# Key projections between other stick-breaking heads, row norms per half row and row tile, value projections inside the cross softmax

## The chip, the cores and the metric

The kernel runs on one core of one Trainium2 chip. The metric is the device time of one execution in microseconds. The five engines of the core (TensorE for matmuls, VectorE, ScalarE, GpSimd, SyncE) each work through their own program in order and wait for each other on semaphores. In the rows TensorE is PE, its weight loads PEld, VectorE is DVE, ScalarE is ACT.

## The reference

A decoder trunk of two layers, 256 rows of 1024 channels, everything in float32. Cut to what matters here:

```python
for i in range(DEPTH):                                   # DEPTH = 2
    proj = rms_norm(h, mix_norm_w[i]) @ w_in[i]
    y_a = s5_mixer(u_ssm, ...)                           # state space group, ends in a GLU
    y_b = retention_mixer(r_q, r_k, r_v, r_g, ...)       # 4 heads
    y_c = stick_breaking_mixer(s_q, s_k, s_v)            # 8 heads of 64 channels
    y = concatenate([rms_norm(y_a, ga), y_b, rms_norm(y_c, gc)])   # 256 + 256 + 512 channels
    h = h + y @ w_out[i]
    hn = rms_norm(h, cross_norm_w[i])
    k, v = split(mem_n @ w_cross_kv[i])                  # mem_n: 256 normed memory rows
    h = h + (softmax(q(hn) @ k.T / 16) @ v) @ w_cross_o[i]         # 4 heads of 256 channels
    hn = rms_norm(h, ffn_norm_w[i])
    h = h + (swiglu(hn) if i % 2 == 0 else top_2_of_8_experts(hn))
return rms_norm(h, final_norm_w)
```

`rms_norm(x, w)` is `x * rsqrt(mean(x*x) + 1e-6) * w`. In a stick-breaking head, z = q k^T, log_fail = log_sigmoid(-z) below the diagonal, and the weights are exp(log_sigmoid(z) + the sum of log_fail over the later keys).

## The kernel before, in words

The work of each engine is written out by hand, in order. The 256 rows are two row tiles t of 128. Weights stream through a ring of 11 slots of 512 KB. SyncE loads them in the order of `plan_jobs`, and each load waits until the job 11 places earlier has been read. Results land in eight PSUM banks. `plan_banks` says in advance which bank holds what, and a product that takes a bank (`claim`) waits until the engine that empties it has done so.

One layer runs on TensorE like this:

1. Norm of h: ScalarE squares whole rows of 1024 with a running sum (L1294), then Ln and Exp over both tiles (L1296, L1298). VectorE multiplies the rows (L1600). TensorE turns them, bank by bank, 16 transposes (L757). VectorE multiplies with the norm weights (`scaled_transposes`, L1612).
2. The projections of w_in (L862, L782, L768).
3. `key_part(l, 0)`: the keys of the memory for cross attention, part 0 of four (L782, 32 instructions in the trace; a half part is 16). They depend on nothing in the layer but their weights.
4. The stick-breaking loop, steps 0 to 10. In step s TensorE does the scores of head s (`sz`, L916 and L918), the running sums of head s-1 (`sc`, L926 to L928), in steps 0 to 3 the scores of a retention head (`rs`, L896 and L897), in steps 1 to 4 the output of the retention head before (L904 to L906), and from step 3 on the output of head s-3 (`so`, L945 and L947). Between `sz` and `sc` of one head stand three ACT operations (L1386, L1388, L1390: abs, exp, ln) and two DVE operations (L1861, L1864). Between `sc` and `so` stand one of DVE (L1854) and one of ACT (L1394). In layer 0 the DVE also does the last quarter of the state scan inside this loop (steps 5, 6, 7: `scan_in`, `scan_run`, `scan_out`), and in both layers the norm of the retention output (steps 4 and 6). `FILLERS` names the steps at whose end a half key part is computed: steps 5, 6, 7, 8.
5. `ybT` (L960), the state output `y` (L970), key part 3, the GLU product (L979), `v(0,0)`, the column sums `ssa` and `ssc` for the norms of y_a and y_c (L988), `v(0,1)`, then the product with w_out (L768), then `v(1,0)` and `v(1,1)`. A `v` is a quarter of the values of the memory (L800, 16 instructions in the trace). They too need nothing but weights. After the GLU product of layer 0 ScalarE issues the loads of the next layer's state weights (`load_ssm`, L1272 to L1277) before it squares for `ssa` (L1424).
6. Norm of h for cross attention, the q product, in which x and w are split in a high and a low part (L745 to L747), four softmax heads (scores L1030, transposes L1040, output L1047), the o product.
7. Norm of h, then the dense part (layer 0) or router and experts (layer 1, about half of all the time).

For the split products ScalarE rounds x to the high part (L1454, L1514) and VectorE forms the low part, both from xT, which VectorE wrote.

## Time and profile before

| | |
|---|---|
| Time, median of 3 runs (lowest to highest) | 1675.89 us (1673.59 to 1676.22) |
| The profiled execution | 1674.72 us, of which the span of the trace is 1672.8 us |
| TensorE busy, share of the span | 1580.8 us, 94% |
| VectorE, ScalarE | 1131.7 us (68%), 852.2 us (51%) |
| Chain that ended last, by engine | PE 91%, ACT 3%, DVE 3% |

Read it as a program on one engine: the chain of work that ended last lies on TensorE for 91% of the span. The rest is spread over short waits. The times in the rows are microseconds from the start of the span. A busy TensorE can be slow: the granted clock (PEclk, 1.00 is 2.4 GHz, 0.50 is 1.2 GHz) says at which of its two levels it worked.

Two views appear below. A row of the view in order of time gives start, length, engine, line, operation, the tile written and those read, shape, and how many; in brackets stands how long the engine was idle before it and whom it waited for. A row of the view by stretches gives the stretch, its length, then for PE, PEld, DVE, ACT and GpSimd the busy time with the number of instructions in brackets, then PEclk, the share of the DMA engines and GB/s.

### The profile page before, as it was taken

To read this page: it belongs to the slowest core of one execution; us is meant where nothing else is said; L and a number is where in the kernel's file an instruction comes from. 1 tells how busy PE (TensorE), PEld (TensorE's weight loads), DVE (VectorE), ACT (ScalarE), POOL (GpSimd) and SP (SyncE) were. 2 spreads that over 40 slices of the span, in tenths; PEclk is the share of its full clock that TensorE was granted. 3 is DMA by queue.
4 is the path that set the end of the run, shared out by engine and by line. 5 is a ranking of instruction groups with operands and counts; after the bars stand their busy time and mean duration, and the time that the engine had idled before them with its cause. 6 is when DMAs were issued, how large, how long until landed. Compare 5 with 4: busy or idle time off the path is not lost.

```text
span 1672.8 us, 22969 instructions
## 1 busy us (share of the span) xinstructions
PE 1580.8 (94%) x6945; PEld 1227.2 (73%) x6945; DVE 1131.7 (68%) x1534; ACT 852.2 (51%) x1180; POOL 56.3 (3%) x70
## 2 busy tenths in 40 slices
PE   7999997899997989997879999999999999999995
PEld 6667556688886657657768788787887878788784
DVE  5936133656544923133379999998989989999995
ACT  4223224444442112224257777776777767777774
POOL 0000000075000000000000000000000000000000
PEclk9987999899998997999789999999999999999998
DMA  8421442466651421342259999999999999999992
GB/s 286 158 76 51 150 155 77 133 202 184 193 173 58 158 94 50 126 151 89 88 178 366 315 364 370 313 366 319 366 359 325 373 307 366 318 365 370 326 366 103
DMA packets 288253, 384.20 MB, mean 230 GB/s; under 512 B 25499, under 2 KB 231067, under 8 KB 288027
## 3 DMA queue, kind: packets, MB, share of 16 engines
q1 hardware_dynamic: 283430, 381.87, 68.3%
q10 hardware_dynamic: 4724, 1.23, 0.3%
q8 instruction: 36, 0.59, 0.1%
q14 instruction: 63, 0.51, 0.1%
HBM read 381.98 MB, written 1.05 MB: 229 GB/s over the span
## 4 chain that ended last, share of the span: by engine, by line
PE 91%; ACT 3%; DVE 3%; issue 1%; SPq 1%; DMA 0%; ACTq 0%; DVEq 0%
PE ps L745 20%; PE ps L747 20%; PE ps L746 19%; PE ps L768 8%; PE ps L782 7%; PE ps L800 3%; PE ps L1161 2%; PE ps L1211 2%; PE ps L1200 1%; PE ps L1047 1%; PE ps L926 1%; PE ps L916 1%; PE ps L945 1%; PE ps L1030 1%; DVE w_lo L2105 1%
## 5 line engine op out<-in xcount | busy, mean ns | idle before, releaser
L2105 DVE TENSOR_TENSOR w_lo<-ring,w_hi 128x1024 fp32r<-128x1024 f32 x528 | 626.4, 1221 | 68.0 <-ACT w_hi L1542 68.0
L1542 ACT CAST w_hi<-ring 128x1024 fp32r<-128x1024 f32 x528 | 519.7, 1048 | 11.6 <-PE ps L747 11.4
L745 PE MATMUL ps<-w_hi,x_hi 128*128 128x512 f32 x944 | 380.5, 403 | 3.0 <-issue 1.5
L747 PE MATMUL ps<-w_lo,x_hi 128*128 128x512 f32 x944 | 369.8, 392 | 0.0
L746 PE MATMUL ps<-w_hi,x_lo 128*128 128x512 f32 x880 | 343.9, 391 | 0.0
L745 PEld LDWEIGHTS ps<-w_hi,x_hi 128*128 128x128 f32 x944 | 178.6, 189 | 41.5 <-issue 5.7
L747 PEld LDWEIGHTS ps<-w_lo,x_hi 128*128 128x128 f32 x944 | 178.0, 189 | 38.0
L746 PEld LDWEIGHTS ps<-w_hi,x_lo 128*128 128x128 f32 x880 | 166.0, 189 | 33.7 <-issue 1.7
L745 PE MATMUL ps<-w_hi,h_hi 128*128 128x512 f32 x440 | 173.8, 395 | 4.9 <-DVE h_lo L2098 4.9
L747 PE MATMUL ps<-w_lo,h_hi 128*128 128x512 f32 x440 | 173.1, 393 | 0.0
L746 PE MATMUL ps<-w_hi,h_lo 128*128 128x512 f32 x440 | 172.1, 391 | 0.0
L1988 DVE TENSOR_TENSOR w_lo<-ring,w_hi 128x1024 fp32r<-128x1024 f32 x66 | 89.1, 1380 | 77.7 <-ACT w_hi L1507 77.7
L745 PEld LDWEIGHTS ps<-w_hi,h_hi 128*128 128x128 f32 x440 | 83.2, 189 | 24.8 <-issue 5.0
L1531 ACT ACTIVATE zone_s<-ps 128x256 f32<-128x256 f32 x88 | 33.9, 385 | 125.7 <-PE ps L747 125.7
L747 PEld LDWEIGHTS ps<-w_lo,h_hi 128*128 128x128 f32 x440 | 83.2, 189 | 17.7
L746 PEld LDWEIGHTS ps<-w_hi,h_lo 128*128 128x128 f32 x440 | 83.2, 189 | 16.9
L768 PE MATMUL ps<-ring,xT 128*128 128x512 f32 x192 | 82.7, 592 | 0.0
L1912 DVE TENSOR_TENSOR w_lo<-ring,w_hi 128x1024 fp32r<-128x1024 f32 x32 | 39.0, 1225 | 51.1 <-ACT w_hi L1443 50.9
L1443 ACT CAST w_hi<-ring 128x1024 fp32r<-128x1024 f32 x32 | 33.6, 1048 | 72.0 <-PE ps L747 47.8
L768 PEld LDWEIGHTS ps<-ring,xT 128*128 128x128 f32 x192 | 36.5, 190 | 45.1 <-issue 45.0
L1535 ACT CAST h_hi<-ps 128x256 fp32r<-128x256 f32 x88 | 32.7, 372 | 71.3 <-PE ps L1200 71.3
L1507 ACT CAST w_hi<-ring 128x1024 fp32r<-128x1024 f32 x66 | 65.0, 1054 | 2.5 <-PE ps L747 2.5
(267 smaller groups left out, 1812.0 us busy)
## 6 DMA issues: line engine op xcount, KB each, us to landing
ring<-in_w_expert_gu SPq DMA_DIRECT2D x704, 256.0 KB, 6.2
ring<-in_w_expert_down SPq DMA_DIRECT2D x176, 512.0 KB, 7.7
ring<-in_w_in SPq DMA_DIRECT2D x44, 512.0 KB, 5.5
ring<-in_w_dense_gu SPq DMA_DIRECT2D x88, 256.0 KB, 3.2
ring<-in_w_cross_kv SPq DMA_DIRECT2D x32, 512.0 KB, 3.7
ring<-in_w_dense_down SPq DMA_DIRECT2D x22, 512.0 KB, 4.7
ring<-in_w_out SPq DMA_DIRECT2D x16, 512.0 KB, 6.2
ring<-in_w_cross_q SPq DMA_DIRECT2D x16, 512.0 KB, 3.5
```

What stands on the lines that cost most here:

```text
L745: nc.tensor.matmul(dst, x, w, start=first, stop=False, skip_group_check=True)
L746: nc.tensor.matmul(dst, x_rest, w, start=False, stop=False, skip_group_check=True)
L747: return nc.tensor.matmul(dst, x, w_rest, start=False, stop=last, skip_group_check=True)
L768: mm = nc.tensor.matmul(banks[t], lhs[:, kk, t * P:(t + 1) * P], w[:, k, :], start=(kk == 0), stop=(kk == KC - 1))
L782: mm = nc.tensor.matmul(bk[:, cc * 256:cc * 256 + 256], ws[kk // 2][:, kk % 2, m:m + P], rhs[:, kk, :], start=(kk == 0), stop=(kk == KC - 1))
L800: mm = nc.tensor.matmul(bk, memT[:, kk, t * P:(t + 1) * P], w[:, kk % 2, :], start=(kk == 0), stop=(kk == KC - 1))
L1507: nc.scalar.copy(w_hi[:, i % STAGES, :], slot_of(n)).then_inc(s["hi_ready"], 1)
L1531: nc.scalar.activation(sg[:, j % 2], bank(("egu", r, j))[:, 0:256], ACT.Silu).then_inc(s["sg_ready"], 1)
L1542: nc.scalar.copy(w_hi[:, i % STAGES, :], slot_of(BASE + i)).then_inc(s["hi_ready"], 1)
L1912: v.tensor_tensor(w_rest, slot_of(job_no[attn_jobs[m]]), w.bitcast(F32), ALU.subtract).then_inc(s["attn_w_lo"], 1)
L1988: v.tensor_tensor(w_lo[:, i % STAGES, :], slot_of(job_no[dense_jobs[i]]), w_hi[:, i % STAGES, :].bitcast(F32), ALU.subtract).then_inc(s["l ...
L2105: v.tensor_tensor(w_lo[:, i % STAGES, :], slot_of(BASE + i), w_hi[:, i % STAGES, :].bitcast(F32), ALU.subtract).then_inc(s["lo_ready"], 1)
```

## The change: what it does

- `FILLERS`: half key parts stand at the end of steps 0, 1, 3 and 5 of the stick-breaking loop instead of steps 5 to 8. Before the loop only the first half of part 0 is left. The second half of part 2 comes after the GLU product. All retention scores use bank 0.
- `ssc` and the ACT and DVE work that belongs to it come directly after `y`, ahead of key part 3. The table load for gelu moves behind it.
- `v(0,0)` and `v(0,1)` move behind the product with w_out. `v(1,0)` and `v(1,1)` move into the softmax heads 1 and 2.
- The product with w_out takes its eighths of the depth in the order 1, 2, 3, 0, and waits for y_a only ahead of the last. The loads follow the same order, and the loads of kv part 3 come after those of q.
- Norms inside the layers: ScalarE squares half rows of 512 as each half of h is complete, adds the first sum through the bias of Ln, and gives each row tile its own Ln and Exp. VectorE scales tile by tile, and TensorE turns tile 0 first, with all four banks claimed. The norms of x, of mem and of the end go by row tile.
- For the split products ScalarE writes the high part and VectorE the low part straight from the PSUM bank (`scaled_by_column`, `transposed_lo`). For the mix and ffn norms of layer 1 ScalarE scales banks 1 and 3 and VectorE banks 0 and 2.

```diff
-FILLERS = {5: (1, 0), 6: (1, 1), 7: (2, 0), 8: (2, 1)}
+FILLERS = {0: (0, 1), 1: (1, 0), 3: (1, 1), 5: (2, 0)}
+KQ = {"out": (1, 2, 3, 0)}
...
-        jobs.extend([(name, l, cb, kq) for kq in range(4)])
+        jobs.extend([(name, l, cb, kq) for kq in KQ.get(name, range(4))])
...
-        for name, cbs in (("kv", (0, 1, 2)), ("out", (0, 1)), ("kv", (3,)), ("q", (0, 1)), ("o", (0, 1))):
+        for name, cbs in (("kv", (0, 1)), ("out", (0, 1)), ("kv", (2,)), ("q", (0, 1)), ("kv", (3,)), ("o", (0, 1))):
...
-                use(h % 2, "rs", l, h)
+                use(0, "rs", l, h)
...
-            def transposes_of_rows(l, which, src):
-
-                for i in range(4):
-                    bk = claim("normT", l, which, i)
-                    for cc in range(2):
-                        for t in range(TT):
+            def transposes_of_rows(l, which, src, m):
+
+                banks = [claim("normT", l, which, i) for i in range(4)]
+                for t in range(TT):
+                    pe.wait_ge(s["hs_ready"], 2 * m + t + 1)
+                    for i in range(4):
+                        for cc in range(2):
                             o = cc * 256 + t * P
                             ch = 2 * i + cc
-                            mm = nc.tensor.transpose(bk[:, o:o + P], src[:, t, ch * P:(ch + 1) * P], ident)
-                    done(mm, "normT", l, which, i)
+                            mm = nc.tensor.transpose(banks[i][:, o:o + P], src[:, t, ch * P:(ch + 1) * P], ident)
+                        if t == TT - 1:
+                            done(mm, "normT", l, which, i)
...
+                    if name == "out" and cb == 0 and kq == order[-1]:
+                        pe.wait_ge(s["ya_T"], l + 1)
...
-                key_part(l, 0)
+                key_part(l, 0, (0,))
...
+                column_sums("ssc", "sqc_ready", sq_c, 4)
                 key_part(l, 3)
                 pe.wait_ge(s["gelu_ready"], l + 1)
                 bk = claim("glu", l)
...
-                value_part(l, 0, 0)
...
-                value_part(l, 0, 1)
-                pe.wait_ge(s["ya_T"], l + 1)
+                key_part(l, 2, (1,))
+                column_sums("ssa", "sqa_ready", sq_a, 2)
                 wait_taken(pe, "ybT", l)
                 pe.wait_ge(s["yc_T"], l + 1)
                 for cb in range(2):
                     rows_product([("out", l, cb, t) for t in range(TT)], yT, "out", l, cb)
                 for t in range(TT):
-                    value_part(l, 1, t)
...
+                    value_part(l, 0, t)
...
                 for hd in range(CH):
                     cross_scores(hd)
+                    if hd in (1, 2):
+                        value_part(l, 1, hd - 1)
+                    if hd == 3:
+                        all_taken(("v", l, 1, 0), ("v", l, 1, 1))
                     if hd:
                         cross_out(hd - 1)
...
+                for t, k in ((0, 0), (0, 1), (1, 0), (1, 1)) if after == "down" else ((0, 0), (1, 0), (0, 1), (1, 1)):
+                    if after == "down":
+                        wait_taken(act, "down", 2 * t + k)
+                    else:
+                        wait_taken(act, after, l, k, t)
+                    part = stat[:, o + 2 * k + t:o + 2 * k + t + 1]
+                    ch.do(nc.scalar.activation(sqj[:, 0:512], src[:, t, 512 * k:512 * k + 512], ACT.Square, accum_out=part))
+                    ch.settle()
+                    if k == 0:
+                        ch.do(nc.scalar.activation(stat[:, o + 4 + t:o + 5 + t], part, ACT.Identity, bias=eps[:, 0:1], scale=1.0 / D))
+                    else:
+                        rstd(t, part, stat[:, o + 4 + t:o + 5 + t])
+
+            def scaled_by_column(l, which, i, dst, weight, wl, then):
+
+                wait_filled(act, "normT", l, which, i)
+                for cc in range(2):
+                    ch_ = 2 * i + cc
+                    ins = nc.scalar.mul(dst[:, ch_, :], bank(("normT", l, which, i))[:, 256 * cc:256 * cc + 256], col(weight, wl, ch_))
+                    if cc:
+                        ins.then_inc(then, 1)
+                    else:
+                        ch.do(ins)
...
+            def transposed_lo(l, which, weight, wl, hi):
+
+                for i in range(4):
+                    wait_filled(dve, "normT", l, which, i)
+                    dve.wait_ge(s[hi[0]], hi[1] + i + 1)
...
+                dve.wait_ge(s["rstdc"], l + 1)
+                for cc in range(4):
+                    ch.do(v.scalar_tensor_tensor(out=yT[:, 4 + cc, :], in0=yT[:, 4 + cc, :], scalar=col("gain", l, 4 + cc), in1=rstd_c,
+                                                 op0=ALU.mult, op1=ALU.mult))
...
+                key_rows(2)
```

What the change does to the order on TensorE is best seen in its program. Three places follow, the same in both layers. A line gives the source line of its own file, the operation, the tile written and those read, columns of one instruction and how many. Before, the start of the stick-breaking loop: the whole of key part 0 (L782), then `sz` (L916, L918), `rs` (L896, L897), the next `sz`, `sc` (L926 to L928).

```order
L782 MATMUL ps<-memT,ring 128x256 x16
L916 MATMUL ps<-zone_s 128x256
L918 MATMUL ps<-zone_s 128x128
L896 MATMUL ps<-ckv 128x256
L897 MATMUL ps<-ckv 128x128
L916 MATMUL ps<-zone_s 128x256
L918 MATMUL ps<-zone_s 128x128
L926 MATMUL ps<-xT,consts 128x256
```

The same place in the changed program, where key parts are L788, `sz` L920 and L922, `rs` L900 and L901, and `sc` L930.

```order
L788 MATMUL ps<-memT,ring 128x256 x8
L920 MATMUL ps<-zone_s 128x256
L922 MATMUL ps<-zone_s 128x128
L900 MATMUL ps<-ckv 128x256
L901 MATMUL ps<-ckv 128x128
L788 MATMUL ps<-memT,ring 128x256 x8
L920 MATMUL ps<-zone_s 128x256
L922 MATMUL ps<-zone_s 128x128
L930 MATMUL ps<-xT,consts 128x256
```

Half of key part 0 now lies between the first scores and the first running sums. Further on, the same half parts lie at the ends of steps 1, 3 and 5, and none in steps 6 to 10.

Before, the stretch after the loop, from `ybT` (L960) to the transposes for the cross norm (L757), with the values as L800 and the column sums as L988.

```order
L960 MATMUL ps<-consts,ckv 128x128 x4
L970 MATMUL ps<-zone_b,zone_s 32x256 x16
L782 MATMUL ps<-memT,ring 128x256 x16
L979 MATMUL ps<-zone_b,wglu 128x256 x4
L800 MATMUL ps<-ring,memT 128x512 x8
L988 MATMUL ps<-zone_b,consts 128x256 x6
L800 MATMUL ps<-ring,memT 128x512 x8
L768 MATMUL ps<-ring,yT 128x512 x32
L800 MATMUL ps<-ring,memT 128x512 x16
L757 MATMUL ps<-consts,hs 128x128 x16
```

The same stretch in the changed program, where column sums are L982, the GLU product L991, the product with w_out L774, values L806 and transposes L759.

```order
L964 MATMUL ps<-consts,ckv 128x128 x4
L974 MATMUL ps<-zone_b,zone_s 32x256 x16
L982 MATMUL ps<-zone_b,consts 128x256 x4
L788 MATMUL ps<-memT,ring 128x256 x16
L991 MATMUL ps<-zone_b,wglu 128x256 x4
L788 MATMUL ps<-memT,ring 128x256 x8
L982 MATMUL ps<-zone_b,consts 128x256 x2
L774 MATMUL ps<-ring,yT 128x512 x32
L806 MATMUL ps<-ring,memT 128x512 x16
L759 MATMUL ps<-consts,hs 128x128 x16
```

Four quarters of values stood here and two are left. The column sums are apart, and between the GLU product and the second of them there is half a key part.

The softmax heads in the changed program: scores are L1032, transposes L1042, outputs L1049, and the values L806 are new.

```order
L1032 MATMUL ps<-ckv,hs 128x256 x8
L806 MATMUL ps<-ring,memT 128x512 x8
L1042 MATMUL ps<-consts,zone_b 128x128 x4
L1049 MATMUL ps<-zone_b,ckv 128x256 x4
L1032 MATMUL ps<-ckv,hs 128x256 x4
L806 MATMUL ps<-ring,memT 128x512 x8
L1042 MATMUL ps<-consts,zone_b 128x128 x4
```

The two quarters stand between the scores of heads 1 and 2 and the transposes of heads 0 and 1.

## Rows read from the trace of the kernel before

**Rows 1.** The page, its first line.

```profile
span 1672.8 us, 22969 instructions
```

**Rows 2.** Stretches: key part 0 and loop (layer 1, 0), loop's end to q product (1, 0).

```profile
610.07:673.02 62.95, 60.55 (x248) 47.81 (x248) 21.49 (x42) 18.20 (x37) 0.00 (x0) 0.78 0.11 34
100.46:166.33 65.87, 63.48 (x250) 49.88 (x249) 32.34 (x58) 20.39 (x40) 0.00 (x0) 0.74 0.12 40
673.02:745.71 72.69, 70.67 (x235) 37.46 (x233) 15.48 (x27) 18.07 (x28) 0.00 (x0) 1.00 0.38 127
166.33:241.43 75.10, 70.93 (x234) 37.38 (x233) 15.46 (x27) 17.95 (x28) 0.00 (x0) 1.00 0.41 131
```

**Rows 3.** Stretches: the low clock inside the loop, layer 1 and layer 0.

```profile
623.18:649.50 26.32, 26.32 (x82) 20.53 (x82) 10.56 (x23) 7.88 (x17) 0.00 (x0) 0.50 0.00 1
111.54:145.20 33.66, 33.66 (x100) 25.91 (x101) 15.53 (x32) 8.40 (x19) 0.00 (x0) 0.50 0.00 0
```

**Rows 4.** PE in order of time, loop of layer 1.

```profile
621.23 0.67 PE L926 MATMUL ps<-xT,consts 128*128 128x256 f32 x2 [2.40 <-DVE xT L1864]
...
629.80 0.69 PE L904 MATMUL ps<-ckv 128*128 128x64 f32 x2
...
631.27 1.22 PE L916 MATMUL ps<-zone_s 64*128 64x256 f32 x2
...
654.16 0.70 PE L916 MATMUL ps<-zone_s 64*128 64x256 f32 x2
...
655.01 0.70 PE L926 MATMUL ps<-xT,consts 128*128 128x256 f32 x2
...
656.09 0.65 PE L945 MATMUL ps<-xT,zone_s 128*64 128x256 f32 x2
...
656.88 3.72 PE L782 MATMUL ps<-memT,ring 128*128 128x256 f32 x16
...
660.53 0.70 PE L916 MATMUL ps<-zone_s 64*128 64x256 f32 x2
```

**Rows 5.** Stretches of layer 0: the DVE's scan_in, scan_run, scan_out inside the loop.

```profile
142.70:147.15 4.45, 4.45 (x15) 3.76 (x16) 4.18 (x7) 0.00 (x0) 0.00 (x0) 0.73 0.00 0
152.60:155.60 3.00, 3.00 (x17) 2.33 (x15) 2.80 (x5) 0.72 (x2) 0.00 (x0) 1.00 0.15 31
157.60:162.05 4.45, 4.45 (x24) 3.64 (x23) 4.15 (x7) 0.00 (x0) 0.00 (x0) 1.00 0.92 336
```

**Rows 6.** ACT and PE in order of time after the loop of layer 0.

```profile
168.97 1.06 ACT L1411 ACTIVATE zone_b<-yT 128x1024 f32<-128x1024 f32 x1 [1.93 <-PE ps L970]
...
177.56 7.03 PE L800 MATMUL ps<-ring,memT 128*128 128x512 f32 x16
...
186.05 0.63 ACT L1424 ACTIVATE zone_b<-zone_b 128x512 f32<-128x512 f32 x1 [6.40 <-issue]
...
186.74 2.86 PE L988 MATMUL ps<-zone_b,consts 128*128 128x256 f32 x12 [2.15 <-ACT zone_b L1424]
```

**Rows 7.** PE in order of time: softmax heads and q product of layer 0.

```profile
271.31 0.66 PE L1040 MATMUL ps<-consts,zone_b 128*128 128x128 f32 x4 [1.85 <-DVE zone_b L1948]
...
287.91 0.66 PE L1040 MATMUL ps<-consts,zone_b 128*128 128x128 f32 x4 [3.61 <-DVE zone_b L1948]
```

**Rows 8.** PE in order of time: the first key part inside the loop of layer 0.

```profile
142.57 4.97 PE L782 MATMUL ps<-memT,ring 128*128 128x256 f32 x16
```

**Rows 9.** Norms: ACT, DVE and PE in order of time, several places.

```profile
39.12 3.85 ACT L1354 ACTIVATE memT<-ps,cols 128x256 f32<-128x256 f32 x8
...
241.43 0.35 PE L745 MATMUL ps<-x_hi,w_hi 128*128 128x256 f32 x1 [2.02 <-ACT x_hi L1454]
...
824.70 1.54 DVE L1600 TENSOR_SCALAR hs<-h,stat 128x1024 f32<-128x1024 f32 x2 [2.08 <-ACT stat L1298]
...
826.30 3.68 PE L757 MATMUL ps<-consts,hs 128*128 128x128 f32 x16 [4.40 <-DVE hs L1600]
...
1665.91 2.48 DVE L2131 SCALAR_TENSOR_TENSOR hs<-h,stat,zone_s 128x1024 f32<-128x1024 f32 x2 [3.14 <-ACT stat L1298]
```

More of the change, by code:

```diff
@@ L218, in plan_banks @@
             rot("cs", l, h)
+            if h in (1, 2):
+                rot("v", l, 1, h - 1)
             if h:
@@ L972, in _, with column_sums @@
                 done(mm, "y", l)
+                def column_sums(key, ready, sq, n):
+                    pe.wait_ge(s[ready], l + 1)
+                    bk = claim(key, l)
+                    for k in range(n):
+                        mm = nc.tensor.matmul(bk[:, 0:256], ones, sq[:, k, :], start=(k == 0), stop=(k == n - 1))
+                    done(mm, key, l)
+                column_sums("ssc", "sqc_ready", sq_c, 4)
                 key_part(l, 3)
@@ L981, in _ @@
                 done(mm, "glu", l)
-                value_part(l, 0, 0)
-                for key, ready, sq, n in (("ssa", "sqa_ready", sq_a, 2), ("ssc", "sqc_ready", sq_c, 4)):
-                    pe.wait_ge(s[ready], l + 1)
-                    bk = claim(key, l)
-                    for k in range(n):
-                        mm = nc.tensor.matmul(bk[:, 0:256], ones, sq[:, k, :], start=(k == 0), stop=(k == n - 1))
-                    done(mm, key, l)
-                value_part(l, 0, 1)
-                pe.wait_ge(s["ya_T"], l + 1)
+                key_part(l, 2, (1,))
+                column_sums("ssa", "sqa_ready", sq_a, 2)
                 wait_taken(pe, "ybT", l)
@@ L1023, in _ @@
                 all_taken(*[(n, l, i) for n in ("q", "kT") for i in range(4)])
-                all_taken(*[("v", l, cb, t) for cb in range(2) for t in range(TT)])
+                all_taken(("v", l, 0, 0), ("v", l, 0, 1))
                 def cross_scores(hd):
@@ L1281, in row_norm @@
             def row_norm(src, after=None, l=None):
-                n = norm_no[0]
+                o = 64 + 12 * norm_no[0]
                 norm_no[0] += 1
-                o = 4 * n
-                for t in range(TT):
-                    for k in range(2):
-                        if after == "down":
-                            wait_taken(act, "down", 2 * t + k)
-                        elif after:
-                            wait_taken(act, after, l, k, t)
-                    ch.do(nc.scalar.activation(sqj, src[:, t, :], ACT.Square, accum_out=stat[:, o + t:o + t + 1]))
-                    ch.settle()
@@ L1328, in _ @@
                     row_norm(h, "down")
+                    for i in (1, 3):
+                        scaled_by_column(l, "mix", i, xT, "mix_norm", l, bank_free[uses["normT", l, "mix", i][0]])
                 def evacuate(key, dst, scale=None):
@@ L1405, in values, with column_rstd @@
                     evacuate(("v", l, cb, t), vr[:, t, 512 * cb:512 * cb + 512])
+                def column_rstd(key, n, dst, sig):
+                    wait_filled(act, key, l)
+                    free(nc.scalar.activation(dst, bank((key, l))[:, 0:256], ACT.Ln, bias=eps[:, 0:1], scale=1.0 / n), key, l)
+                    wait_taken(act, key, l)
+                    nc.scalar.activation(dst, dst, ACT.Exp, scale=-0.5).then_inc(s[sig], 1)
                 wait_filled(act, "y", l)
@@ L1425, in _ @@
                                      ACT.Square).then_inc(s["sqa_ready"], 1)
-                values(0, 0)
-                for key, n, dst, sig in (("ssa", 256, rstd_a, "rstda"), ("ssc", 512, rstd_c, "rstdc")):
-                    wait_filled(act, key, l)
-                    free(nc.scalar.activation(dst, bank((key, l))[:, 0:256], ACT.Ln, bias=eps[:, 0:1], scale=1.0 / n), key, l)
-                    wait_taken(act, key, l)
-                    nc.scalar.activation(dst, dst, ACT.Exp, scale=-0.5).then_inc(s[sig], 1)
+                column_rstd("ssa", 256, rstd_a, "rstda")
                 def attn_w_hi(m):
@@ L1450, in _ @@
                 for t in range(TT):
-                    values(1, t)
+                    values(0, t)
                 for i in range(4):
-                    wait_taken(act, "normT", l, "cross", i)
-                    nc.scalar.copy(x_hi[:, 2 * i:2 * i + 2, :], xT[:, 2 * i:2 * i + 2, :]).then_inc(s["attn_x_hi"], 1)
+                    scaled_by_column(l, "cross", i, x_hi, "cross_norm", l, s["attn_x_hi"])
                 for m in range(2, 8):
@@ L1613, in scaled_transposes @@
                                          w.rearrange("p (c o) -> p c o", o=1).to_broadcast([P, 2, 256]), ALU.mult), "normT", l, which, i)
+            def transposed_lo(l, which, weight, wl, hi):
+                for i in range(4):
+                    wait_filled(dve, "normT", l, which, i)
+                    dve.wait_ge(s[hi[0]], hi[1] + i + 1)
+                    for cc in range(2):
+                        ch_ = 2 * i + cc
+                        ins = v.scalar_tensor_tensor(out=x_lo[:, ch_, :], in0=bank(("normT", l, which, i))[:, 256 * cc:256 * cc + 256],
+                                                     scalar=col(weight, wl, ch_), in1=x_hi[:, ch_, :].bitcast(F32),
+                                                     op0=ALU.mult, op1=ALU.subtract)
+                        if cc:
+                            free(ins, "normT", l, which, i)
+                        else:
+                            ch.do(ins)
             scale_rows(h)
@@ L1872, in _, with key_rows @@
                         (scan_in, scan_run, scan_out)[step - RH - 1](3)
-                for i in range(3):
+                def key_rows(i):
                     dve.wait_ge(s["yb_ready"], l + 1)
```

139 lines of the change are left out of this document (61 added, 78 removed).

## The prediction

> **What bounds the kernel now.** I read the page first. TensorE is busy for nearly all of a span of 1672.8 us [rows 1] and the chain that ended last runs on it, so a gain must be idle time of TensorE or time at its low clock. The experts, about half of the span, are not touched. I then cut the two layers into stretches, to see where TensorE is busy but slow. One stretch stands out: key part 0 and the stick-breaking loop take 62.95 us in layer 1 and 65.87 in layer 0, at a mean clock of 0.78 and 0.74 [rows 2]. The stretch behind them, up to the q product, runs at 1.00, 72.69 and 75.10 us [rows 2]. Inside the loop the clock is at 0.50 without a break for 26.32 and 33.66 us [rows 3], while PE shows no idle time. The third view was PE in order of time at the place where this begins: before the first running sums, at 621.23, PE has waited 2.40 us for the DVE [rows 4], and at 623.18 the clock is down [rows 3]. It comes up again shortly ahead of the first key part at step 5 in layer 1, and within it in layer 0 (142.57 against 145.20 [rows 8, 3]). So the key parts stand where the clock is already up or just rising, and the light work of steps 1 to 4 runs at half speed. Last I read the rows of waits: after the GLU product, in the softmax heads, around the norms.
>
> **What the loop costs at full clock.** From starts of neighbouring pieces at the end of the loop of layer 1 [rows 4]: sz 655.01 - 654.16 = 0.85, sc 656.09 - 655.01 = 1.08, so 656.88 - 656.09 = 0.79, half a key part 660.53 - 656.88 = 3.65. For rs I take the 0.85 of sz, which has as many columns. A retention output takes 631.27 - 629.80 = 1.47 at the low clock [rows 4], half of that is 0.74 (if it were all 1.47, 3 us in four). Eight sz, eight sc, eight so, four rs, four outputs and six half key parts are 6.8 + 8.64 + 6.32 + 3.4 + 2.96 + 21.9 = 50.0 us. Against the stretches above, 12.95 us in layer 1 and 15.87 in layer 0 are wait and low clock.
>
> **Key parts in steps 0, 1, 3, 5.** The half part in step 0 (3.65) lies over the wait of 2.40. The next ones keep dense work in the loop, and the longest run without one, step 2 and most of step 3, is about 8 us. Walking through steps 0 to 5 at full clock I find no wait: each running sum comes more than the 3.25 us after its scores that the ACT and DVE steps need (2.40 of wait and about 0.85 of other pieces [rows 4]). One bank for all retention scores costs nothing then, as its release is in time. So I take the whole 12.95 and 15.87 as removed up to step 5. Bounds: nothing if the clock falls anyway, all of it if not.
>
> New is a tail without key parts, steps 6 to 10. In layer 1 between scores and running sum PE has 1.08 + 0.79 + 0.85 = 2.72 us of work against 3.25, and the DVE's retention norm lies in between once: about 1.8 us of waits (bounds 0.5 and 4). In layer 0 the DVE also has its three scan pieces, 4.45 + 3.00 + 4.45 = 11.9 us [rows 5]. They lay under key parts of steps 5 to 8. Now one part, 3.65, is left, and about 1.05 is the wait already counted: 1.8 + 11.9 - 3.65 - 1.05 = 9.0 us (bounds 4 and 12). By the DVE's order some 1.6 of it falls before the running sums of head 6, 4.4 before those of head 7 and 3.0 before the last output.
>
> **After the loop.** ssc now follows y at once. It waits for the ACT square of 1.06 us [rows 6], with two handovers 1.2 us per layer. Everything behind it for y_c lies under key part 3. Two quarters of values (7.03 each [rows 6]) leave this place, half a key part comes in. In layer 0 the square for ssa ended at 186.05 + 0.63, 9.1 us after the GLU product (the start of the values at 177.56 [rows 6]), because ScalarE issued loads for 6.40 of them. Before, the values covered all but 2.15 [rows 6]. Now 3.65 covers, and 5.5 us stay. In layer 1 nothing is issued there: 9.1 - 6.4 = 2.7 is covered. The order 1, 2, 3, 0 puts three quarters of half the w_out product ahead of y_a. That half has the columns of two quarters of values, so it is 0.75 x 14 = 10.5 us of cover, and the path of y_a costs nothing. If that cover were gone, ACT and DVE would cost about 3 us. The loads follow the new order, and by the order of the ring each is released a whole product of 14 us or more before its use, so I take no wait for DMA (bounds 0 and 4).
>
> **Softmax heads.** The values moved here add 14 us of work that leaves another place, so their own cost is nought. What they cover is the wait of 1.85 us at the first transposes [rows 7]. The wait of 3.61 [rows 7] belongs to the last head, whose ACT and DVE steps start only after the second quarter of values. It stays. Gain 1.85 per layer (bounds 0 and 3.6).
>
> **Norms.** The cross norm is still covered by 14 us of values. Ahead of q PE waited 2.02 after 16 transposes [rows 9] (about 1.9 at full clock, half of 3.68 [rows 9]). Now bank 0 is full after 10 transposes (1.2), ACT takes two products of 3.85 / 8 = 0.48 [rows 9], DVE two of about 0.5: 3.3 against 3.9, gain 0.6 per layer. For the router norm: of one square of 1.06 and its sum's readout less than half (0.45), one scaling, 1.54 / 2 = 0.77, and eight transposes, 1.84 at half clock [rows 9], leave the path, and 0.66 comes in, as two ACT products at 0.48 per bank follow each other. Gain 2.4. For the mix norm of layer 1 the same, but the DVE's state weights lie ahead of its banks: 1.5 (bounds 0.5 and 2.5). Final norm: half of 2.48 [rows 9] less a second Ln and Exp (about 0.6): 0.65. Memory norm: bank 0 fills later, -0.5. The dense norm gains nothing, because ScalarE rounds four weight blocks first and then takes two products per bank (0.96) instead of one copy. The norm of x is covered by the first weights, which arrive later.
>
> **A step lost in layer 0.** PE idles there 4.4 us in one piece in the tail and 5.5 us at ssa. Each is longer than the 2.40 after which the clock fell [rows 4], so I expect it to fall at both. Then the last so (0.7), ybT and y (2.5, from 166.33 to the square at 168.97 [rows 2, 6]) and ssc (8 of 12 of 2.86, 1.9 [rows 6]) take about twice as long, and the dense work that raises the clock loses 4.97 - 3.72 = 1.25 [rows 8, 4]: 6.3 in all. At ssa 0.85 + 1.25 = 2.1. Together 8.4 us.
>
> **Sum.** Layer 1: 12.95 + 1.85 + 0.6 - 1.8 - 1.2 = 12.4. Layer 0: 15.87 + 2.15 + 1.85 + 0.6 - 9.0 - 1.2 - 5.5 - 8.4 = -3.6. Other norms: 2.4 + 1.5 + 0.65 - 0.5 = 4.05. Together 12.8 us. The profiled execution took 1674.72 us, so it would take 1661.9. The median shown lies 1.17 above it, so I predict 1663 us for the median.
>
> **Rivals.** A change of 0.2%, 3.35 us, is about what a measurement of this kernel can tell from none.
>
> *The clock falls in the tail of layer 1 too.* For it: steps 6 to 10 are light, with short waits, and ssc adds one. Against it: before, the pieces after step 8 ran at the full clock. Price: three sc and three so about doubled (5.6), ybT, y and ssc (4.4) and the slow start of key part 3 (1.25), less the 1.8 of waits that slower pieces hide: about 9. Time 1672. The Trainium skill, "TensorE: Matmul & The Clock Gate", section "A second HAM failure mode: psum-queue depth-cycling", speaks for this rival: frequent short idles between groups of matmuls make the clock swing between its levels. The trace bears it out in part: after the 2.40 in the loop the clock fell [rows 4, 3], but after the 1.85 in the softmax heads the transposes took the same 0.66 as the later ones [rows 7].
>
> *The clock holds in layer 0 as well.* For it: in the softmax heads transposes after 1.85 and right after 3.61 of idle still took 0.66 [rows 7]. Against it: 4.4 and 5.5 are the longest idle stretches of the loop and its end in either kernel. It gives back 8.4: 1655.
>
> *The clock falls in the key-free runs inside the loop.* This ends on the other side. Steps 2 and 3 hold 8 us without a key part, steps 4 and 5 another 6. If the clock falls in both, 14 us of pieces grow by about 0.86 of their length (12) and two half key parts start slow (2.6): 14.8 us per layer. Both layers: 1693, slower than before. One layer: 1678, no change. It decides from 13 us of such loss on. For it: at the low clock the same pieces, without idle, did not raise the clock for 26 us [rows 3]. Against it: they run twice as dense in time at the full clock, and no wait lies in them.
>
> *The move does nothing*, because the fall does not come from the wait of 2.40: this is the last rival in one layer, and counted there.
>
> **How the numbers follow.** Chances: my forecast 0.52; falls in layer 1 too 0.22 (1672, half of it under the 0.2%); holds everywhere 0.13 (1655); falls inside the loop 0.13 (one layer 0.08, both 0.05). Faster: 0.52 + 0.13 + 0.11 = 0.76. Same: 0.11 + 0.06 = 0.17. Slower: 0.07. The range 1655 to 1674 holds the first three but for the edges, and the bounds of tail and DMA (4 each).
>
> **What the profile after would show.** PEclk near 1.00 from the first scores to step 5 in both layers, and no wait at the first running sums. In layer 0 waits for the DVE of about 9 us in steps 7 to 10, and a low clock behind them. A wait of about 1.2 at ssc, and of about 5.5 at ssa in layer 0 alone. The wait of 1.85 gone and that of 3.61 still there. Router reached 2.4 us sooner after o. It is wrong if the clock in steps 2 to 5 is at 0.5, or if values or w_out wait for DMA.

## The result, and the profile after

| | before | after |
|---|---|---|
| Median (lowest to highest), 4 runs each | 1674.74 us (1673.20 to 1676.22) | 1644.78 us (1642.15 to 1647.87) |
| Ratio, 95% interval | | 0.9826 (0.9813 to 0.9839) |
| Profiled execution, its span | 1674.72 us, 1672.8 us | 1642.15 us, 1640.3 us |

The change gains 30 us. The prediction said 1663 us with a range of 1655 to 1674: the sign was right, but the time lies below the range, and the gain is more than twice the forecast 12.8. A kernel's executions fall into groups: of 45 of the kernel before beside the experiments, 40 took 1669.7 to 1677.0 us and five about 1660, at a mean granted clock of 0.958 to 0.964 and 0.968 to 0.969. Where the gain came from is read by stretches. Both traces are cut at the same starts on TensorE; the half key part (3.65 us) and the value quarters (14.06 us in each layer) that go to another stretch are taken out. "Forecast" puts the terms of the prediction's sum where they act: 15.87 - 9.0 - 0.7 in the loop of layer 0, 2.15 + 0.6 - 1.2 - 5.5 - 7.7 behind it.

| Stretch (layer) | forecast gain | measured gain |
|---|---|---|
| start to key part 0 (0) | -0.5 | -2.1 |
| key part 0 and loop (0) | 6.2 | 8.0 |
| **loop's end to the first softmax scores (0)** | **-11.7** | **0.25** |
| softmax heads (0) | 1.85 | 2.4 |
| o product and ffn norm (0) | 0 | 1.3 |
| dense part (0) | 0 | 0.0 |
| norm and projections (1) | 1.5 | 2.4 |
| key part 0 and loop (1) | 11.15 | 12.1 |
| loop's end to the first softmax scores (1) | -0.6 | 0.5 |
| softmax heads (1) | 1.85 | 2.3 |
| o product and router norm (1) | 2.4 | 3.9 |
| routing (1) | 0 | 3.3 |
| experts and end | 0.65 | -1.9 |
| sum | 12.8 | 32.5 |

Of the 19.7 us between the two sums, 13.8 are in layer 0, in the loop and above all behind it. First the page after, its first line and the row of granted clock: no slice is below 0.8 (a 9 is 0.90 or more).

```profile
span 1640.3 us, 23078 instructions
...
PEclk9999999999999999999899999999999999999998
```

The stretches of [rows 2], layer 1 and layer 0, then what follows the loop (length, then PE, PEld, DVE, ACT, GpSimd busy, PEclk, DMA share, GB/s):

```profile
597.80:645.00 47.20, 45.41 (x232) 36.04 (x233) 20.87 (x41) 18.98 (x38) 0.00 (x0) 1.00 0.16 56
102.55:156.75 54.20, 46.64 (x235) 36.70 (x233) 31.65 (x57) 19.32 (x39) 0.00 (x0) 0.97 0.14 49
645.00:708.25 63.25, 60.45 (x217) 34.42 (x217) 13.94 (x24) 19.50 (x36) 0.00 (x0) 1.00 0.32 111
156.75:221.31 64.56, 60.71 (x217) 34.33 (x217) 13.92 (x24) 19.50 (x36) 0.00 (x0) 1.00 0.35 117
```

The clock of the loop went from 0.78 and 0.74 [rows 2] to 1.00 and 0.97. TensorE in order of time, waits in layer 0 from the tail of the loop to the w_out product (before: [rows 6]):

```profile
144.66 0.67 PE L930 MATMUL ps<-xT,consts 128*128 128x256 f32 x2 [1.40 <-DVE xT L1898]
...
150.54 0.88 PE L930 MATMUL ps<-xT,consts 128*128 128x256 f32 x2 [3.97 <-DVE xT L1898]
...
155.95 0.65 PE L949 MATMUL ps<-xT,zone_s 128*64 128x256 f32 x2 [2.19 <-ACT xT L1414]
...
160.49 1.99 PE L982 MATMUL ps<-zone_b,consts 128*128 128x256 f32 x8 [1.19 <-ACT zone_b L1435]
...
175.62 1.13 PE L982 MATMUL ps<-zone_b,consts 128*128 128x256 f32 x4 [1.05 <-ACT zone_b L1450]
```

The first three waits stand before the running sums of heads 6 and 7 and the last head output, as forecast, 7.56 us together. In layer 1 the same three are 1.79 us:

```profile
638.96 0.67 PE L930 MATMUL ps<-xT,consts 128*128 128x256 f32 x2 [0.37 <-DVE xT L1898]
...
641.89 0.67 PE L930 MATMUL ps<-xT,consts 128*128 128x256 f32 x2 [1.02 <-DVE xT L1898]
...
644.21 0.65 PE L949 MATMUL ps<-xT,zone_s 128*64 128x256 f32 x2 [0.40 <-ACT xT L1414]
```

In layer 0 the wait at ssc (160.49) is the forecast 1.2, and that at ssa (175.62) is 1.05 where 5.5 was forecast. And the clock behind the 3.97, by single microseconds (PE busy, PEclk):

```profile
150.00:151.00 1.00, 0.46 (x2) 0.93 0.00 0
151.00:152.00 1.00, 1.00 (x5) 0.50 0.00 0
...
153.00:154.00 1.00, 0.76 (x6) 0.50 0.00 0
154.00:155.00 1.00, 0.00 (x0) 0.86 0.00 0
155.00:156.00 1.00, 0.05 (x1) 1.00 0.00 0
```

It did fall after the 3.97, but was back about 3.4 us later (150.9 to 154.3), while TensorE was idle. ybT, y and ssc ran at 1.00. ScalarE between the GLU product and ssa (a row of its queue is an issue of DMA; before: [rows 6]):

```profile
171.16 0.39 ACTq L1277 DMA_DIRECT2D braw<-in_ssm_b_re  x1
...
172.21 1.12 ACTq L1281 DMA_DIRECT2D craw<-in_ssm_c_re  x2
...
174.94 0.63 ACT L1450 ACTIVATE zone_b<-zone_b 128x512 f32<-128x512 f32 x1 [1.89 <-issue]
```

ScalarE idles 1.89 us for these issues, where it was 6.40. In the softmax heads (before: [rows 7]) the wait of 1.85 is gone, the last one is still there, and behind it the clock is low:

```profile
255.91 0.60 PE L1042 MATMUL ps<-consts,zone_b 128*128 128x128 f32 x4
...
279.32 0.65 PE L1042 MATMUL ps<-consts,zone_b 128*128 128x128 f32 x4 [3.61 <-DVE zone_b L1982]
...
280.65 3.62 PE L1049 MATMUL ps<-zone_b,ckv 128*128 128x256 f32 x8 [0.68 <-ACT zone_b L1361]
```

### The profile page after: what moved, and what is told of

It reads as the page before. It is cut to its first block, busy times and chain, and to the rows that moved or that the text cites. A ratio compares the mean times of both kernels' runs of the same rounds, so it can differ in the third digit from the quotient of the medians.

```text
span 1640.3 us, 23078 instructions
## 1 busy us (share of the span) xinstructions
PE 1551.9 (95%) x6945; PEld 1202.2 (73%) x6945; DVE 1124.7 (69%) x1530; ACT 868.2 (53%) x1246; POOL 56.3 (3%) x70
## 3 DMA queue, kind: packets, MB, share of 16 engines
HBM read 381.98 MB, written 1.05 MB: 234 GB/s over the span
## 4 chain that ended last, share of the span: by engine, by line
PE 90%; DVE 4%; ACT 3%; issue 1%; SPq 1%; DMA 1%; ACTq 0%; DVEq 0%
PE ps L746 20%; PE ps L748 20%; PE ps L747 20%; PE ps L774 8%; PE ps L788 7%; PE ps L806 3%; PE ps L1166 2%; PE ps L1216 2%; PE ps L1205 1%; PE ps L1049 1%; PE ps L1032 1%; DVE w_lo L2133 1%; DMA ring<-in_w_in 1%; PE ps L867 1%; ACT w_hi L1565 1%
## 5 line engine op out<-in xcount | busy, mean ns | idle before, releaser
L774 PE MATMUL ps<-ring,xT 128*128 128x512 f32 x192 | 82.7, 592 | 0.0
L1950 DVE TENSOR_TENSOR w_lo<-ring,w_hi 128x1024 fp32r<-128x1024 f32 x32 | 39.0, 1225 | 46.1 <-ACT w_hi L1464 46.0
L774 PEld LDWEIGHTS ps<-ring,xT 128*128 128x128 f32 x192 | 36.5, 190 | 45.1 <-issue 45.0
```

The costliest lines, as they stand in the source:

```text
L774: mm = nc.tensor.matmul(banks[t], lhs[:, kk, t * P:(t + 1) * P], w[:, k, :], start=(kq == order[0] and k == 0), stop=(kq == order[-1] and ...
L1950: v.tensor_tensor(w_rest, slot_of(job_no[attn_jobs[m]]), w.bitcast(F32), ALU.subtract).then_inc(s["attn_w_lo"], 1)
```

## The experiments

Medians of 6 runs (12 for E2 and E9), each with runs of the kernel before on the same chip (medians 1674.71, 1673.79 and 1674.48 us in the three sessions). Single runs of one kernel lie 2 to 10 us apart (18 in E2). A ratio is given with its 95% interval; by the ratios all gains but that of E2 come out 1 to 5 us smaller than by the medians.

### The parts alone: E1, E2, E10

E1 moves the key parts of the kernel before, and nothing else (with the banks that this needs):

```diff
-FILLERS = {5: (1, 0), 6: (1, 1), 7: (2, 0), 8: (2, 1)}
+FILLERS = {0: (0, 1), 1: (1, 0), 3: (1, 1), 5: (2, 0), 8: (2, 1)}
-                key_part(l, 0)
+                key_part(l, 0, (0,))
```

> The kernel before with the key parts alone moved: half parts in steps 0, 1, 3 and 5, the last half in step 8, nothing else changed. Theory now, from the trace of the changed kernel: the loop of layer 1 falls from 62.95 us to about 50.5 and that of layer 0 from 65.87 to about 55.7, because the tail's idle time costs only itself and the low clock behind it lasts 3 to 4 us; with the wait before key part 0 in layer 1 unchanged at 2.05 that is 22.6 us, so about 1652 us. By the prediction's working the clock falls in the tail of layer 0 and stays low up to the first dense work: about 6.3 us more there and 2 more of waits, so 14 us and about 1660. Rival: the gain of the loop needs the new order behind it, then it is under 10 us here (above 1665).

Measured 1648.76 us, ratio 0.9873 (0.9836 to 0.9909): 26 us by the medians, 21 by the ratio. The loops, layer 0 and layer 1 (here and below PE alone is shown as busy):

```profile
100.91:156.78 55.87, 50.51 (x250) 0.97 0.14 48
595.60:645.99 50.39, 49.00 (x249) 1.00 0.16 53
```

So the key parts give most of the gain, and the forecast for them (14 us) was where the size was missed. The wait of 2.05 before key part 0 of layer 1 became 0.15, which neither theory had. The edit shifts the rotation of banks by one, so that this part takes a bank last held by the retention values (emptied by ScalarE at L1373) instead of one held by the transposed retention queries (L1333), which ScalarE empties later. E2 and E11, without that shift, keep the 2.05.

E2 is the kernel before with the row norms of the change alone (all edits of `row_norm`, `transposes_of_rows`, `scale_rows` and what reads them).

> The kernel before with the row norms alone changed (per half row and row tile, and the ScalarE and VectorE sharing what comes out of the transposes). By the prediction's terms, 4.05 and twice 0.6: about 5.3 us, 1669.5 us. Theory now: the norms also shorten TensorE's idle pieces so that less of the light work behind them runs at the low clock (routing of layer 1: 25.37 us became 22.05, the norm ahead of it 3.9 shorter), in all 10 to 11 us, so 1664 us, and the clock of the logits of the router is at 1.00 as in the changed kernel. Rival: the clock at the logits comes from something else of the change; then they are at 0.50 and the gain is 5 to 7.

Measured 1668.61 us, 0.9962 (0.9934 to 0.9991): 6 us, near the 5.3 of the prediction's terms. The theory's 10 was wrong: routing took 25.3 us as before.

E10 is E1 and E2 together, so the change without its third part.

> The changed kernel without its third part: value projections, sums of squares and the order of the output product stand where they stood before; key parts in steps 0, 1, 3, 5 and 8, and the new row norms. Theory, that the parts add: 1648.8 for the key parts alone less the 6.1 that the norms alone gave, 1642 to 1644 us, so the third part is worth nothing or costs 2 us, as the terms of the prediction have it (1.85 gained twice in the softmax heads, against 1.2 twice at the squares and a few us at the tail of layer 0, which loses a half key part). Rival: the third part is where the gain that was not forecast comes from; then this kernel is slower than 1650 us.

Measured 1648.86 us, 0.9866 (0.9833 to 0.9899). That is E1's time: the norms' 6 us did not add to it. Beside it in the same session the full change took 1643.79, so the third part is worth some 5 us by the medians, though single runs of the two overlap. By the traces of E10 and of the change in that session (E12) its gain lies in the softmax heads (2.2 and 3.8 us, low clock included), its cost of 1 to 2 us per layer in the tail of the loop and behind it. As to the norms, the traces of E1 and E10 show where their gain went: the loop of layer 0, the softmax heads of layer 1 and the routing took 57.02, 28.58 and 23.68 us after 55.87, 26.61 and 22.05, at clocks of 0.94, 0.85 and 0.64 after 0.97, 0.94 and 0.69. That is 4.8 us of low clock. Why the clock was lower there is left open, and the intervals are some 5 us wide to each side.

### One wait: E3, E9, E6, E11

E3 is the changed kernel with only step 0 filled early.

```diff
-FILLERS = {0: (0, 1), 1: (1, 0), 3: (1, 1), 5: (2, 0)}
+FILLERS = {0: (0, 1), 5: (1, 0), 6: (1, 1), 7: (2, 0)}
```

> The changed kernel with only the half key part of step 0 early; those of steps 1, 3 and 5 go to steps 5, 6 and 7. The wait of 2.40 us before the first running sums stays covered, steps 1 to 4 have no dense work. If the wait alone lets the clock fall (the prediction's mechanism): clock 1.00 in steps 1 to 4 and a time within 3 us of the changed kernel's 1644.8, or a little below it in layer 0, since key parts then lie in the tail. If the dense work in steps 1 and 3 is what holds the clock: it falls in steps 1 to 4, up to 15.7 us of pieces per layer take twice as long less the waits that hides, 10 to 26 us more, 1655 to 1671.

Measured 1636.75 us, 0.9793 (0.9758 to 0.9829): 8 us faster than the change, and the slowest of its runs (1638.66) is faster than every run of the change. Loops of layer 0 and 1, and steps 1 to 4 of layer 0, where no key part stands:

```profile
100.62:147.65 47.03, 45.20 (x234) 1.00 0.16 56
591.28:636.96 45.68, 45.28 (x233) 1.00 0.17 58
109.32:127.00 17.68, 17.68 (x100) 1.00 0.00 1
```

17.68 us of light work without a gap run at 1.00, so dense work among it is not needed. The key parts in the tail now lie over the scan again: of the 7.56 us of waits 1.83 is left.

E9 is E3 with step 0 empty again: its half part goes to step 5, behind the wait, and the three others move one step back.

```diff
-FILLERS = {0: (0, 1), 5: (1, 0), 6: (1, 1), 7: (2, 0)}
+FILLERS = {5: (0, 1), 6: (1, 0), 7: (1, 1), 8: (2, 0)}
```

> The same as the kernel with only step 0 filled (1636.75 us), but with that half part in step 5 and the others in steps 6, 7 and 8: the two differ in the cover of the wait before the first running sums alone, steps 1 to 4 hold no dense work in either. Theory, that this one wait costs the clock: it falls 2 us after the wait and stays at 0.50 for 26 us or more up to the key part of step 5, as in the kernel before; some 13 us per layer, 1660 to 1666 us. Rival, that the changes behind the loop hold the clock: no more than the wait of 2.4 in each layer, 1642 us.

Measured 1663.37 us, 0.9953 (0.9936 to 0.9969): 27 us slower than E3. The wait before the first running sums of layer 1, and the stretches of E9 (loops, then the low clock in layer 1):

```profile
610.54 1.19 PE L930 MATMUL ps<-xT,consts 128*128 128x256 f32 x2 [2.40 <-DVE xT L1898]
```

```profile
100.45:161.44 60.99, 58.60 (x234) 0.75 0.09 33
602.84:663.71 60.87, 58.47 (x232) 0.75 0.10 34
...
612.00:640.00 28.00, 28.00 (x87) 0.50 0.00 1
```

The pair E3 and E9 shows it: the cover of one wait of 2.40 us (2.39 in layer 0) decides over at least 28 us at half clock in each layer.

E6 leaves step 0 empty too, but fills steps 1, 2, 3 and 5.

```diff
-FILLERS = {0: (0, 1), 1: (1, 0), 3: (1, 1), 5: (2, 0)}
+FILLERS = {1: (0, 1), 2: (1, 0), 3: (1, 1), 5: (2, 0)}
```

> The changed kernel with the half key part of step 0 moved away: half parts in steps 1, 2, 3 and 5. The wait before the first running sums (2.40 us before) is open again, dense work follows 3.4 us later in step 1. Theory, that this wait makes the clock fall and dense work brings it back: a wait of 2.4 in both layers, the clock at 0.50 from about 2 us after it to the key part of step 1 or 2, 4 to 7 us per layer more in all: 1653 to 1659 us. Rival, that dense work soon behind holds the clock: only the wait itself, 5 us for both layers: 1650 us, clock 1.00 throughout.

Measured 1657.34 us, 0.9908 (0.9880 to 0.9935). Layer 1 from the wait on, and the tail of layer 0:

```profile
613.99:623.50 9.51, 9.51 (x27) 0.50 0.00 1
...
156.00:166.00 10.00, 7.18 (x48) 0.50 0.01 2
```

Early key parts shorten the low clock from at least 28 us to about 10, they don't prevent it. The second row is close to what the prediction had expected of the changed kernel's tail: here the clock stayed low through ybT and y, though it was back before ssc.

E11 is the kernel before with one edit.

```diff
-FILLERS = {5: (1, 0), 6: (1, 1), 7: (2, 0), 8: (2, 1)}
+FILLERS = {0: (0, 1), 5: (1, 0), 6: (1, 1), 7: (2, 0), 8: (2, 1)}
-                key_part(l, 0)
+                key_part(l, 0, (0,))
```

> The kernel before with one edit: the second half of key part 0 goes into step 0, behind the first scores, where TensorE waited 2.40 us; all else stays, the other key parts in steps 5 to 8 too. Theory, that this wait makes the clock fall: 13.6 us less in layer 1, 15 to 17 less in layer 0, clock 1.00 through the loop; the rest as before: 1643 to 1646 us. Rival, that early dense work in steps 1 and 3 is needed too without the other edits: the gain stays below 10 us, above 1665.

Measured 1642.99 us, 0.9834 (0.9800 to 0.9869), the time of the whole change (1643.79 in the same session):

```profile
99.78:148.57 48.79, 48.79 (x251) 1.00 0.16 54
589.16:638.02 48.86, 48.86 (x248) 1.00 0.13 44
```

No idle time and full clock in both loops; the prediction had put the work at 50.0 us.

### The tail and the rest: E5, E4, E8, E13, E12

E5 is the changed kernel with layer 0's last scan pieces in steps 1, 3 and 5.

```diff
-                    if l == 0 and step >= RH + 1 and step < RH + 4:
-                        (scan_in, scan_run, scan_out)[step - RH - 1](3)
+                    if l == 0 and step in (1, 3, 5):
+                        (scan_in, scan_run, scan_out)[step // 2](3)
```

> The changed kernel with the last scan of layer 0 (three VectorE pieces of 4.45, 3.00 and 4.45 us) in steps 1, 3 and 5 of the head loop in place of steps 5, 6 and 7, where the VectorE has idle time. Theory: the 7.56 us that TensorE waits in the tail of layer 0 are this scan; moved under the early key parts they shrink to the 1.8 of layer 1, and the low clock of 3.4 us behind them goes too: 6 us faster than the changed kernel, 1638 to 1640 us. Rival: the scan makes the running sums of heads 2 and 4 late; then a wait comes into the middle of the loop, the clock falls there, and the time is 1645 us or more.

Measured 1635.50 us, 0.9785 (0.9760 to 0.9811). The tail of layer 0 now waits like that of layer 1:

```profile
145.85 1.17 PE L930 MATMUL ps<-xT,consts 128*128 128x256 f32 x2 [1.40 <-DVE xT L1898]
...
149.67 0.67 PE L930 MATMUL ps<-xT,consts 128*128 128x256 f32 x2 [0.32 <-DVE xT L1898]
...
151.99 0.65 PE L949 MATMUL ps<-xT,zone_s 128*64 128x256 f32 x2 [0.40 <-ACT xT L1414]
```

2.12 us in place of 7.56, so the waits were the scan, as the prediction said. The profiled execution is the slowest of the six runs (1642.51); its clock fell even after the 1.40.

E4: the trace after shows why the last softmax head waits. The VectorE's maximum of that head (L1975) stands behind a low part of an o weight (L1950), which waits for ScalarE to round it:

```profile
274.64 1.22 DVE L1950 TENSOR_TENSOR w_lo<-ring,w_hi 128x1024 fp32r<-128x1024 f32 x1 [2.23 <-ACT w_hi L1464]
275.79 0.68 DVE L1975 TENSOR_REDUCE cstat<-ps 128x2 f32<-128x512 f32 x1
```

```diff
-                    if hd >= 2:
-                        attn_w_lo(o0 + hd - 2)
+                    if hd == 1:
+                        attn_w_lo(o0)
+                        attn_w_lo(o0 + 1)
```

and on ScalarE the same, ahead of the copy of the transposes.

> The changed kernel with the rounding of the first two blocks of the output projection's weights moved from heads 2 and 3 of the cross attention to head 1, on ScalarE and VectorE, under the value projection there. Theory: the wait of 3.61 us before the last transposes is the VectorE's, whose maximum of the last head stands behind the low part of such a block; with it away the wait goes almost wholly in both layers (7 us), and the low clock behind it too (about 2 us in layer 0 and 4 in layer 1): 1632 to 1638 us. Rival: the blocks' transfers land too late for head 1, or the wait is the ScalarE's chain itself; then the wait stays or moves to head 2 and the time is that of the changed kernel, 1645.

Measured 1633.48 us, 0.9774 (0.9739 to 0.9809). The wait is 0.47 and the softmax heads keep the full clock, in 33.65 us after 38.35:

```profile
277.74 0.66 PE L1042 MATMUL ps<-consts,zone_b 128*128 128x128 f32 x4 [0.47 <-DVE zone_b L1983]
```

```profile
247.07:280.72 33.65, 30.47 (x113) 1.00 0.29 94
```

E8 joins E3 and E4.

> Two edits together: only the half key part of step 0 early (others in steps 5, 6, 7), and the rounding of the first two blocks of the output projection in head 1 of the cross attention. They act in different stages, so the gains should add: 1636.75 less 11.3 = 1625.5 us. Rival: the clock falls elsewhere in exchange and takes half of it, about 1631 us.

Measured 1621.37 us, 0.9706 (0.9681 to 0.9731): they add, with 4 us to spare.

E13 adds to E8 that the two engines take one weight block and one pair of columns in turn at the start of the dense part.

```diff
-                    for i in range(HI_AHEAD):
-                        hi_block(i)
-
                     for i in range(4):
+                        hi_block(i)
                         scaled_by_column(l, "ffn", i, x_hi, "ffn_norm", l, s["xT_hi"])
```

> The fastest kernel so far (step 0 alone filled, output projection's blocks rounded in head 1, 1621.4 us) with ScalarE and VectorE taking, at the start of the dense block of layer 0, weight block and normalised columns in turn in place of four weight blocks first. TensorE waits 5.4 us there. Theory: the wait shrinks by 2.7 to 2.9 us, the clock behind it falls a little later or for less: 1616 to 1619 us. Rival: the next weight blocks become late by as much, no change, 1621 us.

```profile
300.48 0.47 PE L746 MATMUL ps<-w_hi,x_hi 128*128 128x512 f32 x1 [2.74 <-DVE x_lo L1640]
```

The wait fell from 4.77 in E8 (5.39 in the changed kernel) to 2.74. Median 1619.78 us, 0.9695 (0.9661 to 0.9730), the fastest of all, but not told apart from E8 by the medians.

E12 is the changed kernel once more.

> The changed kernel once more, beside the others: 1642 to 1648 us as in its first runs. Its trace shows whether the low clock in the tail of layer 0 is again as short as 3.4 us (the theory) or lasts to the first dense work, as the prediction had it (some 6 us more between the last running sums and key part 3).

Measured 1643.79 us, 0.9844 (0.9809 to 0.9879). Two low stretches in the tail of layer 0, and y in this trace:

```profile
148.50:151.00 2.50, 2.50 (x10) 0.50 0.00 0
154.00:160.00 6.00, 4.82 (x40) 0.72 0.01 3
```

```profile
155.28 3.53 PE L974 MATMUL ps<-zone_b,zone_s 128*32 128x256 f32 x32
```

A mean of 0.72 over 6.00 us is 3.4 us at 0.50. This second fall covers y, which took 3.53 us here and 1.97 in the first trace of the same kernel:

```profile
157.33 1.97 PE L974 MATMUL ps<-zone_b,zone_s 128*32 128x256 f32 x32
```

The stretch from the loop's end to the q product is 66.34 us here after 64.56 there. Of the nine traces with the new order behind the loop, y of layer 0 is slow in five (E3, E4, E6, E12, E13) and took 1.97 in four (the first trace, E5, E8, E9); ssc runs at full clock in all nine. From the loop's end to the first softmax scores the five took 90.4 to 91.0 us and the four 88.8 to 88.9. So a fall there costs 1.5 to 2.2 us where it comes, and 6.3 were forecast.

## Why the prediction was right or wrong

- **What bounds, and the loop at full clock: right.** The wait of 2.40 [rows 4] is what costs the time: E3 against E9 shows it. E11 gives both loops at 48.8 us where 50.0 was computed, so 14.1 and 17.1 us were there to gain, for 12.95 and 15.87.
- **Key parts in steps 0, 1, 3, 5: right in the sum, wrong in the reason for three of them.** No waits came in steps 0 to 5 and the clock stayed at 1.00. But "the next ones keep dense work in the loop" was not needed (E3), and taking them out of the tail cost the 8 us between E3 and the change (the two loops are 47.03 and 45.68 us in E3, 54.20 and 47.20 in the change).
- **The tail: right.** Layer 1 waited 0.37, 1.02 and 0.40 us, 1.8 in all as forecast; layer 0 7.56 for 9.0, by the scan (E5).
- **"A step lost in layer 0": this is the step that failed.** It took 8.4 us off, on the grounds that a fall lasts until dense work raises the clock again, as in the loop before [rows 3]. After the 3.97 the clock was back in 3.4 us, with TensorE idle. In E12 it fell a second time, again for 3.4 us, at a cost of 1.8 us, and was back before ssc; behind the 1.05 at ssa it did not fall. E6 shows that a longer stay (10 us) does occur, around two waits of 2.41 and 2.82, but there too it ended before ssc. The price was taken from the worst row as if it were the usual one. The 7.7 us of this step that lie behind the loop and the 4.45 of the next point account for the 11.95 us by which that stretch of the table was missed.
- **ssa in layer 0: mis-sized.** 1.05 instead of 5.5, although the covering work is the half key part that was foreseen. The mistake was to carry over the 6.40 us of issue [rows 6] as fixed. E1 has it still, with one pair of loads taking 5.31 us while the DMA engines are full:

```profile
169.57 5.31 ACTq L1276 DMA_DIRECT2D craw<-in_ssm_c_re  x2
```

```profile
169.50:174.90 5.40, 5.40 (x13) 2.09 (x11) 0.03 (x1) 0.60 (x1) 0.00 (x0) 1.00 1.03 315
```

In the changed kernel the same pair took 1.12 us, in a trace where no weights moved just before (DMA share 0.00 from 171.10 to 172.20). It took 5.18 to 5.50 in all five traces with the old order behind the loop, and 1.12 to 1.26 in all nine with the new one. The cause stays open. Busy DMA engines during the issue are not enough for it: in the changed kernel their share was 0.99 from 172.20 to 173.40, while the pair was issued. That transfers already under way hold the issue up would fit (share 0.98 in E1 just before), but was not tried by itself.
- **ssc, softmax heads, norms: right within a few tenths to 1.6 us.** 1.19 for 1.2; the 1.85 gone and the 3.61 still there; norms alone 6 us for 5.3, though the norms ahead of the first loop cost 2.1 us for 0.5. That the dense norm gains nothing because ScalarE rounds four blocks first fits too: that wait is 5.39, and taking blocks and columns in turn leaves 2.74 of it (E13).
- **Not in the sum at all:** the bank that key part 0 of layer 1 takes (1.9), and the clock around the later norms. Routing took 22.05 us in the change and in E1, 23.7 in E4 and E10, 25.3 in E2 and E3, with the same code: how soon the clock falls or comes back there differs from kernel to kernel, so its 3.3 us cannot be put down to the change. Nor can the 1.9 us that the experts and the end took longer: they took 816.3 to 816.4 us in before, E6, E8, E10 and E11 and 817.9 to 818.2 in all other traces, E1 among them, which has the code of before there. What makes that difference is open.
- **The rivals.** The clock falling in layer 1's tail: no, 1.00 from 597.80 to 708.25 despite its three short waits and the 1.19 at ssc; in layer 0's tail, with waits of 1.39, 3.98 and 1.94, it fell and rose twice in E12. The Trainium skill, "TensorE: Matmul & The Clock Gate", section "A second HAM failure mode: psum-queue depth-cycling", has frequent short idles between groups of matmuls swing the clock: the trace of layer 1 disagrees, that of layer 0 in E12 agrees as to the swing, but its waits are few and up to 3.98 us long. The clock holding in layer 0 as well (1655) came nearest; with ssa at 1.05 it would have given 1650. What spoke for it was misread: the transposes after 3.61 in the softmax heads took 0.66 [rows 7], but the clock fell right behind them, as the eight outputs of that head show against those of the head before, in the trace of before:

```profile
282.31 1.99 PE L1047 MATMUL ps<-zone_b,ckv 128*128 128x256 f32 x8 [0.68 <-ACT zone_b L1333]
...
289.24 3.78 PE L1047 MATMUL ps<-zone_b,ckv 128*128 128x256 f32 x8 [0.68 <-ACT zone_b L1333]
```

Falling in key-free runs: no (E3).
- **Two small slips in the sums** move nothing: the 14.8 us of the last rival is 12 + 2.6 = 14.6, and the 0.85 for ssa is 4 of 12 of 2.86, 0.95, by [rows 6].

## What to carry to other kernels

Look for the wait that stands just ahead of a long stretch of light work, and put one piece of independent dense work over it: here that one edit gave the whole 30 us (E11), and spreading more pieces over a stretch that already ran at full clock only took cover away from where waits were left (E3). A price read where the clock stayed down for 30 us need not hold at another place: here it was about three times too high at the least (6.3 us for 0 to 2.2). Nor is the time of an issue fixed: the same pair of loads took 5.31 us and 1.12. When a change has several parts, run the smallest edit that touches the suspected wait by itself.

## What the runs showed of the hardware

A fall of the clock lasted very different times: at least 28 us of light work without a gap in E9, about 10 with dense pieces among it (the loops of E6) or around two waits (its tail in layer 0), 3.4 us in the changed kernel, where the clock came back while TensorE was idle, and 3.4 us in E12, where it came back with TensorE in y. Light work that began at full clock kept it: 17.68 us without a gap in E3.

The length of the wait alone does not decide whether the clock falls. It fell after 2.39 to 3.98 us in the loops, the tail and the softmax heads, but also after 1.40 in the tail of E5, while after 1.40 and 2.19 in the changed kernel it stayed at 1.00. After the same 1.84 us it fell in E13 and stayed at 1.00 in E8. What else decides is left open.
